# Four PSUM banks instead of three and two for the two halves of an up projection

### Which function is being tuned?

```python
def conv_ffn(x, buf, w_up, conv_w, conv_b, w_down):
    h = x @ w_up
    a, g = h[..., :D_FF], h[..., D_FF:]
    ap = concatenate([buf, a], axis=1)
    c = conv_b + sum(conv_w[j] * ap[:, j:j + S] for j in range(3))
    return (silu(c) * g) @ w_down, ap[:, S:]

def decoder_layer(x, ...):
    # input projection; differential attention; state-space model
    x = x + concatenate([o, z]) @ w_o
    f, new_buf = conv_ffn(rmsnorm(x, norm_ffn), conv_buf, w_up, conv_w, conv_b, w_down)
    return x + f, ...
y = rmsnorm(x, final_norm)
```

### Which lines change?

The convolution half gets four banks: `fpa2`, a new one `fpa4`, and the two of `opx0`. The gate half gets four: the two of `opx1` and the two transpose banks, which are now allocated as 512 32-bit values and viewed as bfloat16 by the transposes. A fourth `cbuf` is placed in SBUF that holds nothing live at that time. All indices go by x % 4, and the waits look back four steps. In the first steps the waits follow the new order of the banks: step 0 for 16 residual additions, step 2 for all 17 and for the last copy of the transposes.

```diff
--- before.py
+++ after.py
@@ -1366,10 +1366,13 @@
         dx = [at("dxt%d" % j, [128, D], F32, hn2T_at + 4096 * j) for j in range(3)]
         jk = at("djunk", [128, D], BF16, hn2T_at + 4096 * 3)
         px = [g.ps("opx%d" % j, [128, 2, 512], F32, st) for j in range(2)]
-        ptr = [g.ps("optr%d" % j, [128, 8, 128], BF16, st) for j in range(2)]
+        ptrf = [g.ps("optr%d" % j, [128, 512], F32, st) for j in range(2)]
+        ptr = [t_.bitcast(BF16)[:, :].rearrange("p (a b) -> p a b", b=128) for t_ in ptrf]
         pa3 = g.ps("fpa2", [128, 512], F32, st)
-        pa = [px[0][:, 0, :], px[0][:, 1, :], pa3[:, :]]
-        pg = [px[1][:, 0, :], px[1][:, 1, :]]
+        pa4 = g.ps("fpa4", [128, 512], F32, st)
+        pa = [pa3[:, :], pa4[:, :], px[0][:, 0, :], px[0][:, 1, :]]
+        pg = [px[1][:, 0, :], px[1][:, 1, :]] + [t_[:, :] for t_ in ptrf]
+        cbuf.append(at("cbuf3", [128, 412], F32, g.low_at + 50304))
         mixT = g.mixT
 
         s_wob, s_par = g.s_wob, g.sem("o_par")
@@ -1493,19 +1496,22 @@
                 w, k = fc // 2, fc % 2
                 if x < 5:
                     pe.wait_ge(s_hn, min(18, (c0 + nb + 127) // 128 + 1))
-                    if x < 3:
+                    if x == 0:
+                        pe.wait_ge(s_x, 16)
+                    if x == 2:
                         pe.wait_ge(s_x, 17)
+                        pe.wait_ge(s_hn, 18)
                 if b == 0 and k == 0:
                     pe.wait_ge(s_w[w % 2], 32 * (w // 2 + 1))
-                if x >= 3:
-                    pe.wait_ge(s_tap, x - 2)
+                if x >= 4:
+                    pe.wait_ge(s_tap, x - 3)
                 for kc in range(8):
-                    m = pe.matmul(pa[x % 3][:, :nb + 2], lhsT=wup[0][w % 2][:, kc, k * 128:(k + 1) * 128], rhs=hn2T[:, kc, c0:c0 + nb + 2], start=(kc == 0), stop=(kc == 7))
+                    m = pe.matmul(pa[x % 4][:, :nb + 2], lhsT=wup[0][w % 2][:, kc, k * 128:(k + 1) * 128], rhs=hn2T[:, kc, c0:c0 + nb + 2], start=(kc == 0), stop=(kc == 7))
                 m.then_inc(s_pa, 1)
-                if x >= 2:
-                    pe.wait_ge(s_mT, x - 1)
+                if x >= 4:
+                    pe.wait_ge(s_mT, x - 3)
                 for kc in range(8):
-                    m = pe.matmul(pg[x % 2][:, :nb], lhsT=wup[1][w % 2][:, kc, k * 128:(k + 1) * 128], rhs=hn2T[:, kc, 2 + c0:2 + c0 + nb], start=(kc == 0), stop=(kc == 7))
+                    m = pe.matmul(pg[x % 4][:, :nb], lhsT=wup[1][w % 2][:, kc, k * 128:(k + 1) * 128], rhs=hn2T[:, kc, 2 + c0:2 + c0 + nb], start=(kc == 0), stop=(kc == 7))
                 m.then_inc(s_pg, 1)
 
         def act_up():
@@ -1514,14 +1520,14 @@
                 if x < len(STEPS):
                     fc, b, c0, nb = STEPS[x]
                     act.wait_ge(s_pa, x + 1)
-                    if x >= 3:
-                        act.wait_ge(s_mT, x - 2)
-                    act.activation(out=cbuf[x % 3][:, :nb], in_=pa[x % 3][:, 2:2 + nb], func=AF.Identity, scale=cvw[:, 2, fc:fc + 1], bias=cvb[:, fc:fc + 1]).then_inc(s_cv, 1)
+                    if x >= 4:
+                        act.wait_ge(s_mT, x - 3)
+                    act.activation(out=cbuf[x % 4][:, :nb], in_=pa[x % 4][:, 2:2 + nb], func=AF.Identity, scale=cvw[:, 2, fc:fc + 1], bias=cvb[:, fc:fc + 1]).then_inc(s_cv, 1)
                     if b == 4:
-                        act.activation(out=aend[:, fc, :], in_=pa[x % 3][:, 408:414], func=AF.Copy).then_inc(s_end, 1)
+                        act.activation(out=aend[:, fc, :], in_=pa[x % 4][:, 408:414], func=AF.Copy).then_inc(s_end, 1)
                 if x:
                     n1 = STEPS[x - 1][3]
-                    act.activation(out=cbuf[(x - 1) % 3][:, :n1], in_=cbuf[(x - 1) % 3][:, :n1], func=AF.Silu)._wait_ge(s_tap, x).then_inc(s_sl, 1)
+                    act.activation(out=cbuf[(x - 1) % 4][:, :n1], in_=cbuf[(x - 1) % 4][:, :n1], func=AF.Silu)._wait_ge(s_tap, x).then_inc(s_sl, 1)
 
         def dve_up():
             for i in range(17 - NX, 17):
@@ -1529,7 +1535,7 @@
             for x in range(len(STEPS) + 1):
                 if x < len(STEPS):
                     fc, b, c0, nb = STEPS[x]
-                    cb_, pa_ = cbuf[x % 3], pa[x % 3]
+                    cb_, pa_ = cbuf[x % 4], pa[x % 4]
                     w1, w0 = cvw[:, 1, fc:fc + 1], cvw[:, 0, fc:fc + 1]
                     n0 = nb - NSC if b == 4 else nb
                     dve.wait_ge(s_cv, x + 1)
@@ -1545,7 +1551,7 @@
                 if x:
                     f1, b1, c1, n1 = STEPS[x - 1]
                     dve.wait_ge(s_pg, x)
-                    dve.tensor_tensor(out=mT[:, f1, c1:c1 + n1], in0=cbuf[(x - 1) % 3][:, :n1], in1=pg[(x - 1) % 2][:, :n1], op=ALU.mult)._wait_ge(s_sl, x).then_inc(s_mT, 1)
+                    dve.tensor_tensor(out=mT[:, f1, c1:c1 + n1], in0=cbuf[(x - 1) % 4][:, :n1], in1=pg[(x - 1) % 4][:, :n1], op=ALU.mult)._wait_ge(s_sl, x).then_inc(s_mT, 1)
 
 
         def sp_down():
```

### What does the profiler show before the change?

The page is one execution under the profiler, slowest core; times in us unless marked ns, Lnnn a source line. Parts: engine busy times, 40 slices in busy tenths (PEclk is TensorE's granted clock), DMA queues, the critical chain, the costliest instruction groups (busy, mean ns, idle before and its releaser), DMA issues.

```text
span 1370.9 us, 18357 instructions; the slowest of 8 cores (1356.1 to 1370.9 us)
## 1 busy us (share of the span) xinstructions
PE 1033.9 (75%) x6152; PEld 513.1 (37%) x6152; DVE 884.5 (65%) x1258; ACT 546.9 (40%) x1115; POOL 355.4 (26%) x344
## 2 busy tenths in 40 slices
PE   1568894424345786766776699899999999999998
PEld 0234442212112343333332244454544444444443
DVE  3796778698446999897983077566565665622322
ACT  2345665333134665664663143333333333311111
POOL 4222333267433465543642110001100000000000
PEclk9778998555576888987987799999999999999999
DMA  8555755111389999998999777033343321032331
GB/s 186 161 177 166 209 200 174 26 31 47 64 189 174 240 258 253 250 255 217 250 251 197 128 186 267 26 54 55 66 79 72 55 39 32 0 110 108 108 123 47
DMA packets 61394, 189.59 MB, mean 138 GB/s; under 512 B 10436, under 2 KB 21444, under 8 KB 52600
## 3 DMA queue, kind: packets, MB, share of 16 engines
q0 software_dynamic: 27072, 124.79, 40.3%
q1 hardware_dynamic: 34232, 63.63, 14.4%
HBM read 216.49 MB, written 29.62 MB: 180 GB/s over the span
## 4 chain that ended last, share of the span: by engine, by line
PE 38%; DVE 23%; issue 12%; DMA 11%; POOL 6%; SPq 3%; ACT 3%; POOLq 2%; DVEq 0%; ACTq 0%
PE opx L1581 12%; PE opx L1508 9%; PE opx L1503 6%; DVE s_kt L129 5%; DVE s_sc L130 4%; PE opx L1431 3%; PE fpa L1503 3%; DMA s_vb<-cache_v,s_idx 2%; DMA raw_cs<-c_re 2%; POOLq L73 2%; DMA kt_early<-cache_k,s_idx 2%; DMA oxt<-xp 1%; POOL s_kt L113 1%; DMA s_kt<-cache_k,s_idx 1%; POOL ass L1248 1%
## 5 line engine op out<-in xcount | busy, mean ns | idle before, releaser
L1215 ACT ACTIVATE eE<-psS 128x512 bf16<-128x512 f32 (+3 forms) x320 | 153.1, 532 | 101.6 <-PE psS L1154 61.0
L1508 PE MATMUL opx<-hn2T,wup 128*128 128x410 bf16 (+1 forms) x880 | 171.9, 337 | 14.1 <-DVE mT L1548 9.1
L1581 PE MATMUL opx<-wdb,mT 128*128 128x512 bf16 (+1 forms) x748 | 163.4, 382 | 2.5 <-DVE mT L1548 2.5
L1148 PE MATMUL psS<-qkT 64*128 64x512 bf16 (+3 forms) x320 | 65.7, 402 | 74.8 <-ACT eE L1215 49.1
L1508 PEld LDWEIGHTS opx<-hn2T,wup 128*128 128x128 bf16 x880 | 79.7, 97 | 99.2 <-issue 45.2
L1503 PE MATMUL opx<-hn2T,wup 128*128 128x412 bf16 (+1 forms) x592 | 116.7, 340 | 0.0
L129 DVE TENSOR_TENSOR s_kt<-s_kt,s_qbc 128x2048 f32<-128x2048 f32 x48 | 109.6, 2282 | 2.4 <-DMA s_kt<-cache_k,s_idx 2.1
L130 DVE TENSOR_REDUCE s_sc<-s_kt 128x32 f32<-128x2048 f32 x48 | 109.7, 2286 | 1.7
L1519 ACT ACTIVATE cbuf<-opx,f_cvb,f_cvw 128x410 f32<-128x410 f32 (+1 forms) x74 | 51.3, 694 | 145.7 <-PE opx L1503 145.7
L120 POOL DMA_INDIRECT s_vb<-cache_v,s_idx x64 | 82.3, 1286 | 99.8 <-PE s_pso L1126 72.7
L1126 PE MATMUL s_pso<-s_vb,s_pdz 128*16 128x512 bf16 x256 | 84.0, 463 | 32.0 <-DMA s_vb<-cache_v,s_idx 20.7
(11 more groups left out here) (278 smaller groups left out, 1711.6 us busy)
## 6 DMA issues: line engine op xcount, KB each, us to landing
wup<-w_up POOLq DMA_DIRECT2D x22, 512.0 KB, 8.0
xt<-xp SPq DMA_DIRECT2D x16, 512.0 KB, 5.9
oxt<-xp SPq DMA_DIRECT2D x16, 512.0 KB, 7.9
xscr<-oxt SPq DMA_DIRECT2D x16, 512.0 KB, 6.9
dxt<-xscr SPq DMA_DIRECT2D x16, 512.0 KB, 3.3
o_yp<-dxt SPq DMA_DIRECT2D x16, 512.0 KB, 2.6
wdb<-w_down POOLq DMA_DIRECT2D x22, 256.0 KB, 10.5
winb<-w_in POOLq DMA_DIRECT2D x4, 1024.0 KB, 14.1
```

Source lines behind the costliest of these rows:

```text
L1215: act.activation(out=eE[i % 4][:, qlo:512], in_=psS[i % 3][:, qlo:512], func=AF.Exp, scale=0.125)._wait_ge(s_qk, i + 1).then_inc(s_ex, 1)
L1508: m = pe.matmul(pg[x % 2][:, :nb], lhsT=wup[1][w % 2][:, kc, k * 128:(k + 1) * 128], rhs=hn2T[:, kc, 2 + c0:2 + c0 + nb], start=(kc == 0), ...
L1581: m = pe.matmul(px[i % 2][:n, hf, :], lhsT=mT[:, fc, c0:c0 + n], rhs=wdb[:, fc, hf * 512:(hf + 1) * 512], start=(fc == 0), stop=(fc == NFC ...
```

### What were the times without the change?

| | us |
|---|---|
| median of 3 runs | 1375.38 |
| lowest and highest run | 1373.95 and 1377.76 |
| span of the profiled execution, slowest core (core 0) | 1370.9 |
| spans of the eight cores | 1356.1 to 1370.9 |
| TensorE busy | 1033.9 (75%) |
| VectorE busy | 884.5 (65%) |
| ScalarE busy | 546.9 (40%) |
| GpSimd busy | 355.4 (26%) |

### What was predicted before the run?

Bound: latency around the up projection's ring of two gate banks, not an engine. Span 1370.9 - 24.45 us of pauses, other terms 0, gives 1346.45 us, a median of 1350.9 us; 8-in-10 range 1347.5 to 1356.7.

### What happened to the run time?

Run time went down by 1.7%.

| | before | changed |
|---|---|---|
| median, us | 1376.98 (5 runs) | 1351.77 (5 runs) |
| lowest and highest | 1373.95 and 1377.76 | 1350.53 and 1355.01 |
| span of the profiled execution | 1370.9 (core 0) | 1348.6 (core 2) |

The ratio is 0.9825, with a 95% interval of 0.9812 to 0.9838: 24 us less of 1377, between 22 and 26. The forecast was 1350.9 us and a gain of 24.45. The profiled run of the changed kernel took 1350.53 us, 1.9 us more than its span of 1348.6. Some executions of every kernel are slower by some per cent while a die's cores show a lower clock; the ratios and medians in this document are of the others alone.

What follows compares the result with a forecast made beforehand.

Steps and rivals of the forecast that it cites:

- The bound: Up projection: TensorE's gate groups wait for product x-2 in a ring of two banks; pauses total 24.45 us.
- the chain of 4.32 us: Up projection: time from the start of convolution group x-1 to the end of product x-2, before the change.
- the three groups of 4.18: Up projection: gate group x wants to start three matmul groups, 4.18 us, after convolution group x-1 starts.
- The size: Up projection, steps 1 to 109: 325.25 us falls to 300.8 at 2.785 us a step, a gain of 24.45 us.
- The convolution half at nothing: Up projection: four convolution banks and the fourth cbuf gain nothing by themselves, since that wait never binds.
- its 7.6 us: Up projection: product x ends 7.1 to 7.6 us after convolution group x starts; gate group x+4 wants to start at 12.5.
- What is late next: Up projection after the change: no other engine binds; VectorE at 1.84 and ScalarE at 1.14 us a step stay under 2.785.
- The border: Up to down projection: TensorE pauses 2.75 us instead of 2.47; loss 0 to 1.8 us, taken as 0.
- The rival with a lower clock: Up projection: denser TensorE work gets a lower clock; at 0.83 the kernel takes 1412 us; chance 0.03.
- Part of it: Up projection rival: another pause of 0.53 us stays in each five-block cycle; gain 13 us, time 1362 us; chance 0.05.
- The median: Whole kernel: 4.5 us outside core 0's span, taken as unchanged, turn a 1346.45 us span into a 1350.9 us median.

Runs made afterwards that it cites:

- the longer chain: Kernel before plus a 0.27 us VectorE memset of dead buffers ahead of every product: median 1388.25 us, ratio 1.0107.
- the other order: Kernel before, all banks kept; on ScalarE and VectorE, SiLU and product of a step follow the taps of the same step: ratio 0.9846.
- the start filled: Changed kernel with up-projection steps 0 and 1 issued ahead of the last two groups of transposes: 1351.41 us, ratio to the kernel before 0.9774.
- the changed kernel's second profile: Changed kernel unedited, run again beside the version with both border edits: 1353.86 us, ratio to the kernel before 0.9834.
- the pause filled: Changed kernel with the down projection started before the last products: 1347.3 us, ratio 0.9741; with the first steps also issued early: 1343.15 us, 0.9759.

### Why was the prediction right?

**The bound.** It said: a latency around a ring of two gate banks, not an engine. Every run agrees. The pause also comes out of its two numbers: the chain of 4.32 us is 0.14 us longer than the three groups of 4.18, the gate group starts 0.15 us after the product's end (1004.84 and 1004.99 in the earlier trace rows), and the sum of 0.29 us is the pause of 1.67 - 1.39 = 0.28 us. A third bank alone, or a shorter chain alone, brings the whole gain; a longer chain costs 9.3 us before and nothing after; other banks alone do nothing.

**The size.** 325.25 us to 300.8 was said, 300.92 measured. The step of 2.785 us from start-to-start distances held in 108 steps. On core 0 of the kernel before, 65 of the 109 gate groups from step 1 on pause, together for 24.4 us.

**The convolution half at nothing.** Right, and shown by its own run. The prediction didn't draw from its own numbers that one gate bank would have been enough: its 7.6 us against 12.5 with four banks are 7.6 against 9.75 with three.

**What is late next.** VectorE at 1.84 us a step was said to stay clear. It did, with more room than its busy time shows.

**The border.** This term was sized for one core. Core 0 takes 163.0 us from the first to the last down matmul in both kernels, as said. Cores 2 and 4 didn't. The down projection's weight loads on core 2, before and after:

```profile
L1581 PEld LDWEIGHTS opx<-wdb,mT x748: 80/98/98, 1189.3 to 1350.4; 128*128 128x128 bf16 x176, 128*4 128x4 bf16 x11
...
L1587 PEld LDWEIGHTS opx<-wdb,mT x748: 81/98/147, 1179.1 to 1341.7; 128*128 128x128 bf16 x176, 128*4 128x4 bf16 x11
```

That is 161.1 us before, at a granted clock of 1.00 from its start on, and 162.6 after; core 4 went from 161.2 to 162.8. (Some of their matmul records are missing, so I go by the weight loads.) They paid some 1.5 us of the term's upper bound of 1.8, and their tails fell by 22.8 and 22.1 us where core 0's fell by 24.3. Core 2 is the slowest of the changed kernel's profiled execution. Taking 0 because core 0 already pays was right for core 0, and not for the core that set the time there; the range had room for it.

**The clock.** The rival with a lower clock didn't come in the profiled execution: 1.00 over 300.92 us of unbroken matmuls, on all eight cores. The 13/16 that the Trainium skill's page TensorE: Matmul & The Clock Gate (Seeing it yourself) states for three or more cores of a die is not what this stage shows.

**Part of it.** No pause of another kind showed up. The distances at fifth blocks are 1.39 to 1.40 us like the others. The bound in this rival was too small all the same: it took 0.53 us for the largest pause of before, which is the largest of the earlier trace rows. On core 0 one gate group stands 2.20 us behind its convolution group (1138.26 and 1140.46 us), a pause of 0.80.

**The median.** 4.5 us were taken for what lies around the span; the changed kernel's profiled run has 1.9. Its span came out at 1348.6 us, 2.2 over the 1346.45 of the sum. The estimate mixed one execution's span with the median of others; the two misses are of opposite sign, and that the median came out 0.9 us off is partly luck.

### What carries over to other kernels?

Size a ring of buffers by the time from a producer's start to its consumer's end, in periods of the producer, and read pauses from start-to-start distances: an engine shown 96% busy here had 7% to give. Before adding buffers look at the consumers' order, as a product queued behind the next step's work can be all of the wait. At a stage's borders look for work of the next stage that needs nothing of the last steps; here it filled the pause and the clock stayed at 1.00.

### What did the runs show of the hardware?

The length of a VectorE instruction depends on what stands ahead of it. Directly behind a memset of 128x256 the 128x410 product took 0.52 us, and 0.57 directly behind a tap; the first tap took 0.53 us behind a memset and 0.65 after idle time; the second tap took 0.65 directly behind the first. Why a memset ahead shortens them, and a tap does not, no run shows. An engine shown busy 1.84 us a step took another four instructions of 0.27 us in a step of 2.785 without delay.

Whether TensorE's clock falls at a border differs from core to core and from execution to execution. With 2.5 us of pause ahead of the down projection (the kernel before, the one with the convolution half's banks alone, the kernel before with the longer chain), five of 24 cores kept a clock of 1.00 and took about 161.3 us for the down projection; the others took about 163. With 2.75 us (the changed kernel's two profiles, three gate banks, the other order, the start filled) one of 40 kept it: core 1 of the changed kernel's second profile, whose tail is 479.6 us. With 3.0 us and more (the changed kernel with extra VectorE instructions) none of 24 did. With the pause filled all 16 kept it. These are counts of single executions, and all five of the first group come from two of its three; so that the shorter pause keeps the clock more often is not shown.
